# A two-layer decoder step on one core: token-wise norms, last rows flipped between down products, small products beside the query chunks and inside the last head

### What does this kernel compute?

```python
for l in range(2):
    x = x + 0.5 * _swiglu(_rmsnorm(x, norm_g[l, 0]), w_ffn_in[l, 0], w_ffn_out[l, 0])
    h = _rmsnorm(x, norm_g[l, 1])
    # l = 0: 256 channels of causal pooling beside an mLSTM (4 heads x 192)
    # l = 1: sparse attention (12 query heads x 64, 2 kv heads) beside a gated 3-tap convolution (256 channels)
    y = mixer(h)
    x = x + y
    x = x + 0.5 * _swiglu(_rmsnorm(x, norm_g[l, 2]), w_ffn_in[l, 1], w_ffn_out[l, 1])
return _rmsnorm(x, final_g), states

def _rmsnorm(x, g):
    y = x * rsqrt(mean(x * x, axis=-1) + EPS)
    return y * g
```

### What does the change do?

1. **Norms 1, 4 and 6 with tokens on partitions.** The mean is made by products in which the squares are the stationary operand and one column of 1/1024 the moving one: five tiles of tokens give a tile of 128 tokens x 5. Root and reciprocal then run over 5 columns (`rtok`). For norms 1 and 4, five products spread `rtok` over all partitions again, into PSUM (`rinv_wide`), and the multiply reads it there. A one-column root (`warm`) is issued ahead of the wait, so that the table is loaded.
2. **Output.** In FFN 3's last pass VectorE scales each finished chunk of x by the gain alone into h, and TensorE flips the first two token tiles of chunk c-2 between the down products. The factor of each token is applied when the flipped rows leave PSUM, the left half by VectorE, the right half by ScalarE; SP issues the stores.
3. **Last head.** The rows of gates and the key flips for the sample tokens go before the last head's numerators, the weights behind them; VectorE's and ScalarE's parts move too. Denominators are computed once for a head over all 128 partitions: one product for all four heads' own tokens, then two for each head. The spread of the rows gets four more products.
4. **Odd mixer.** The small products go behind chunks 3 and 6 to 11, into unused columns of those chunks' own banks; the prefix goes behind chunk 3. GpSimd no longer waits for the landing of the convolution's rows. SP's key loads get a wait for the last query chunk.
5. **win_s.** Its copy moves from the head of `pool_odd` to FFN 1, after its fourth part.

```diff
+                if f == 3:
+                    for c in range(2, NK):
+                        down(DOWN_AT[1] + c, 1, 0)
+                        for t in range(2):
+                            flip_y(pe, t, c - 2)
...
+                    if p == 1 and f == 3:
+                        dve.wait_ge(down_free, DOWN_BASE[r] + 13 + c)
+                        dve.tensor_scalar(h[:, c], x[:, c, :], gain(6, c), None, ALU.mult).then_inc(h_ready, 1)
...
+            if r in TOKEN_NORM:
+                pe.wait_ge(down_free, DOWN_BASE[r])
+                pe.matmul(ps[:, b, 0:KTILES], ident, const("zeros")[:, 0:KTILES], start=True, stop=False,
+                          skip_group_check=True)
+                for c in range(n, NK):
+                    v = sq_sum if c == n else sq[c % 2]
+                    if c == n:
+                        pe.wait_ge(acc_ready, ADDS_AT[r] + n)
+                    else:
+                        pe.wait_ge(sq_ready, NK * r + c + 1)
+                    for t in range(KTILES):
+                        w = tok_tile(t)
+                        mm = pe.matmul(ps[0:w, b, t:t + 1], v[:, 128 * t:128 * t + w], const("mean")[:, 0:1],
+                                       start=False, stop=(c == NK - 1), skip_group_check=True)
+                mm.then_inc(sq_used, 1)
+                return
...
+            if r in TOKEN_NORM:
+                act.activation(warm, const("eps"), ACT.Sqrt)
+                act.wait_ge(sq_used, r + 1)
+                act.activation(rtok, ps[:, MEAN_BANK[r], 0:KTILES], ACT.Sqrt, bias=const("eps")).then_inc(rms_ready, 1)
...
+            if r in (1, 4):
+                pe.wait_ge(rinv_ready, r + 1)
+                for t in range(KTILES):
+                    w = tok_tile(t)
+                    mm = pe.matmul(rinv_wide[:, 128 * t:128 * t + w], rtok[0:w, t:t + 1].broadcast_to([w, 128]),
+                                   ident[0:w, 0:w], start=True, stop=True)
+                mm.then_inc(rinv_spread, 1)
...
+            act.wait_ge(rinv_ready, 7)
...
+                act.activation(yt[0:w, t, 512:1024], ps[0:w, Y_BANK[t] + 1, :], ACT.Identity, scale=rtok[0:w, t:t + 1]
+                               ).then_inc(y_copied, 1)
...
+                if hd == H4 - 1:
+                    pe_decode_rows(pe)
...
+                if hd == H4 - 1:
+                    pe_decode_weights(pe)
...
+            pe.matmul(ps[:, 2, 0:H4 * TS], ones[0:TS, :], wts[0:TS].rearrange("p h t -> p (h t)"),
+                      start=True, stop=False, skip_group_check=True)
...
-                for c, a, b, e in pieces(hd):
-                    pe.matmul(ps[a:b, 2, 32 * c:32 * c + 32], ones[0:TS, 0:b - a], wts[0:TS, hd],
-                              start=True, stop=False, skip_group_check=True)
-                    for i, (ci, ai, bi, _) in enumerate(pieces(hd)):
-                        mm = pe.matmul(ps[a:b, 2, 32 * c:32 * c + 32], ones[ai:bi, 0:b - a], qna[ai:bi, ci],
-                                       start=False, stop=(i == 1), skip_group_check=True)
+                for i, (ci, ai, bi, _) in enumerate(pieces(hd)):
+                    mm = pe.matmul(ps[:, 2, 32 * hd:32 * hd + 32], ones[ai:bi, :], qna[ai:bi, ci],
+                                   start=False, stop=(i == 1), skip_group_check=True)
...
-            po.dma_start(win_s[0, :, 0:508].rearrange("b k r g d -> b k (r g d)"),
-                         state_win_kv[0, :, 4:512].rearrange("b k r g d -> b k (r g d)")).then_inc(stored, 16)
...
-            po.wait_ge(crow_stored, 32)
...
-            for s, n in ((crow_stored, 32), (conv_ready, 2), (pre_ready, 1), (kc_ready, 1), (vc_ready, 1), (table_keys_in, 16)):
+            for s, n in ((step_done, STEP_Q + 2), (crow_stored, 32), (conv_ready, 2), (pre_ready, 1), (kc_ready, 1), (vc_ready, 1), (table_keys_in, 16)):
...
+            def beside(j):
+
+                b = 2 * ((j + 1) % 4)
+                if j == 3:
+                    pe.wait_ge(cm_in, 16 * 27)
+                    for c in range(2):
+                        mm = flip(pe, ps[:, b, HALF + 16 * c:HALF + 16 * c + 16], cs_rows[0:2 * NB, 128 * c:128 * c + 128])
+                elif j == 6:
+                    for kv in range(2):
+                        mm = compress(pe, b, HALF + 32 * kv, lambda p: kvtok[:, p, 128 * kv:128 * kv + 128], 4, kv, 32)
+                elif j == 8:
+                    pe.wait_ge(pre_ready, 1)
+                    pe.matmul(ps[:, b, HALF:HALF + 32], cmp_bd[:, 0], pre_p[:, 0:32], start=True, stop=True)
+                    mm = pe.matmul(ps[:, b + 1, HALF:HALF + 128], pre_p[:, 32:160], cmp_bd[:, 1], start=True, stop=True)
+                else:
+                    at, t0 = (256, 0) if j == 7 else (256, 2) if j == 9 else (512, 0) if j == 10 else (512, 2)
+                    for t in range(2):
+                        mm = flip(pe, ps[:, b + t, HALF:HALF + 128], kvtok[:, t0 + t, at:at + 128])
+                    if t0 == 2:
+                        mm = flip(pe, ps[:, b, HALF + 128:HALF + 128 + TS], kvtok[0:TS, 4, at:at + 128])
+                return mm
+
...
+                if j == 3 or j >= 6:
+                    mm = beside(j)
...
+            pool_squares(po, 2)
+            po.wait_ge(part_done, PART + 4)
+            po.dma_start(win_s[0, :, 0:508].rearrange("b k r g d -> b k (r g d)"),
+                         state_win_kv[0, :, 4:512].rearrange("b k r g d -> b k (r g d)")).then_inc(stored, 16)
+            pool_squares(po, 3)
+            pool_squares(po, 4)
```

More of the change, by code:

```diff
@@ L652, in dve_norm @@
             dve.wait_ge(rms_ready, r + 1)
[L653 removed]
+            if r in TOKEN_NORM:
+                dve.reciprocal(rtok, rtok).then_inc(rinv_ready, 1)
+            else:
+                dve.reciprocal(rinv, rinv).then_inc(rinv_ready, 1)
             dve.wait_ge(rinv_ready, r + 1)
[L655 to L658 removed]
             if r in (1, 4):
+                dve.wait_ge(rinv_spread, (1, 4).index(r) + 1)
                 for c in range(NK + 1):
@@ L1397, in act_even @@
                     floor(hd + 1)
+                else:
+                    act_decode_rows(act)
                 act.wait_ge(cp_done, hd + 1)
@@ L2527, in _ @@
             load_ffn(sp, 3, STEP_FFN3)
+            sp_final(sp)
         @block.gpsimd
```

217 lines of the change are left out of this document (118 added, 99 removed).

### What did one profiled run look like?

One profiled execution on the slowest core, in us unless ns is written; L12 is line 12 of the kernel. 1 busy time (PEld: TensorE's weight loads), 2 busy tenths in 40 slices (PEclk: granted clock), 3 DMA queues, 4 the chain that ended last, 5 costly groups with the idle time before them and its releaser, 6 DMA issues.

```text
span 2599.3 us, 44709 instructions
## 1 busy us (share of the span) xinstructions
PE 2464.8 (95%) x18826; PEld 2284.5 (88%) x18826; DVE 1070.0 (41%) x1566; ACT 638.0 (25%) x923; POOL 379.5 (15%) x470
## 2 busy tenths in 40 slices
PE   7999998999999999999999999887887789999997
PEld 7999997998768999999999999785555569999997
DVE  5442434422434443345443342322663435442443
ACT  3211213222122221123221122232553222211212
POOL 1000002400131000001000001204775610000001
PEclk9999999998979999999999999896999989999999
DMA  5223222213023223213222322231307733223211
GB/s 180 73 73 122 65 81 84 71 64 105 10 74 130 77 70 114 83 56 111 93 81 81 98 73 92 91 100 34 98 2 212 198 95 116 95 73 118 68 62 54
DMA packets 216819, 232.31 MB, mean 89 GB/s; under 512 B 13642, under 2 KB 203515, under 8 KB 216473
## 3 DMA queue, kind: packets, MB, share of 16 engines
q1 hardware_dynamic: 205136, 199.53, 24.4%
q0 software_dynamic: 10912, 28.48, 3.6%
q10 hardware_dynamic: 624, 2.23, 0.2%
HBM read 220.89 MB, written 13.55 MB: 90 GB/s over the span
## 4 chain that ended last, share of the span: by engine, by line
PE 87%; DVE 4%; issue 3%; POOL 3%; DMA 2%; ACT 1%; POOLq 1%; SPq 0%; DVEq 0%; ACTq 0%
PE ps L363 61%; PE ps L1034 6%; PE ps L1020 5%; PE ps L1929 3%; POOL ring L1832 1%; PE ps L1136 1%; PE ps L1944 1%; DMA ring<-in_w_in_odd_dram 1%; PE ps L2025 1%; POOLq L1857 1%; PE ps L2054 1%; PE ps L1162 1%; PE ps L2036 1%; PE ps L577 1%; PE ps L1236 1%
## 5 line engine op out<-in xcount | busy, mean ns | idle before, releaser
L363 PE MATMUL ps<-h_hi,w_split 128*128 128x272 f32 x5632 | 939.7, 288 | 13.1 <-DVE h_lo L595 8.7
L363 PEld LDWEIGHTS ps<-h_hi,w_split 128*128 128x128 f32 x5632 | 797.6, 189 | 14.5 <-DVE w_split L439 8.8
L363 PE MATMUL ps<-h_lo,w_split 128*128 128x272 f32 x2816 | 584.3, 289 | 0.0
L363 PE MATMUL ps<-g_hi,w_split 128*128 128x272 f32 x2816 | 466.3, 287 | 0.0
L363 PEld LDWEIGHTS ps<-h_lo,w_split 128*128 128x128 f32 x2816 | 443.3, 189 | 0.0
L363 PEld LDWEIGHTS ps<-g_hi,w_split 128*128 128x128 f32 x2816 | 396.2, 188 | 0.0
L432 ACT CAST w_split<-ring 128x2048 fp32r<-128x2048 f32 (+2 forms) x149 | 249.3, 1673 | 363.8 <-PE ps L363 363.8
L439 DVE TENSOR_TENSOR w_split<-ring,w_split 128x2048 fp32r<-128x2048 f32 (+2 forms) x152 | 306.1, 2014 | 49.5 <-ACT w_split L432 48.9
L363 PE MATMUL ps<-g_lo,w_split 128*128 128x272 f32 x1408 | 291.3, 288 | 0.0
L479 DVE TENSOR_TENSOR ns<-ps,ns 128x544 f32<-128x544 f32 x88 | 63.8, 725 | 477.0 <-PE ps L363 476.1
L452 ACT ACTIVATE ns<-ns 128x544 f32<-128x544 f32 x88 | 58.0, 659 | 822.0 <-DVE ns L479 822.0
(11 more groups left out here) (411 smaller groups left out, 2458.3 us busy)
## 6 DMA issues: line engine op xcount, KB each, us to landing
ring<-in_w_ffn_in_dram SPq DMA_DIRECT2D x88, 1024.0 KB, 7.5
ring<-in_w_ffn_out_dram SPq DMA_DIRECT2D x48, 768.0 KB, 4.7
ring<-in_w_in_even_dram SPq DMA_DIRECT2D x13, 1024.0 KB, 5.3
pages_t<-in_cache_nsa_kv_dram SPq DMA_DIRECT2D x80, 128.0 KB, 2.2
pages_t<-in_cache_nsa_kv_dram SPq DMA_DIRECT2D x160, 64.0 KB, 3.6
ring<-in_w_ffn_out_dram SPq DMA_DIRECT2D x16, 512.0 KB, 5.4
ring<-in_w_in_odd_dram SPq DMA_DIRECT2D x8, 768.0 KB, 6.3
pages_t<-in_cache_nsa_kv_dram POOLq DMA_DIRECT2D x48, 128.0 KB, 3.7
```

The source lines that it names most:

```text
L363: mm = pe.matmul(ps[:, b + s, 0:HALF], w, v[:, HALF * s:HALF * s + HALF], start=first and q == 0, stop=last and q == 2)
```

### How long did it take before?

| | |
|---|---|
| median of 3 runs | 2611.19 us (2596.1 to 2614.03) |
| the profiled execution's own time | 2600.99 us |
| its span in the profile | 2599.3 us |
| TensorE busy | 2464.8 us, 95% |
| VectorE, ScalarE, GpSimd busy | 1070.0, 638.0, 379.5 us |
| granted TensorE clock, mean | 0.962 |

### What was predicted before the run?

TensorE, busy 95% of the span, was taken as the bound. Terms summed to 42.0 us saved: 2559 us from the profiled execution, 2569 from the median; the forecast was the middle, 2564, range 2546 to 2586.

### What happened to the run time?

The kernel now needs 1.7% less time.

The changed kernel takes 2561.0 us (median of 4 runs, 2556.2 to 2564.3) against 2608.9 for the kernel before (median of 4, 2596.1 to 2614.0): a ratio of 0.983, 95% interval 0.9805 to 0.985. A repeat of the same kernel later gave 2562.8 (5 runs) and 0.984 (0.983 to 0.986). The profiled execution took 2562.4 us with a span of 2560.4; the one before had a span of 2599.3, so the two traces to be compared differ by 38.9 us. The forecast was 2564.

What follows compares the result with a forecast made beforehand.

Steps and rivals of the forecast that it cites:

- Norm 1: First scaled chunk starts earlier through a reciprocal over five columns, with a 1.1 us spread: gain 2.4 us, 1.3 at half clock.
- Norm 4: Same shorter reciprocal, but with the spread at half clock costing 2.2 us: gain 1.1 us, between 0 and 2.2.
- Last head and decode: Denominators save 5.9 us, extra row products and possible half clock take some back: gain 2.5 us, between -2 and +6.
- win_s: Moving the 4 MB copy frees a weight load before the odd mixer's first chunk: 7.2 us wait plus 1.5 clock, 8.7.
- Odd mixer: GpSimd's first shift of the queries comes earlier behind the last chunk: gain 17.0 us, between 12 and 19, the largest term.
- The step on the convolution: In the odd mixer, GpSimd's 22.1 us convolution waited for the prefix copy; moved, it ends about 1 us behind the old chunk end.
- shifted whole: The attention loop behind the odd mixer, paced by the chain through GpSimd, moves earlier as a whole.
- Output: From the last norm's mean to the end, 12.0 us for 23.6, less 1.3 for flips: gain 10.3 us, between 8 and 12.
- (a): Rival: clock halves some 3.5 us behind each small group in chunks 6 to 10 and FFN 3; 19 us lost, 2583; chance 0.12.
- (b): Rival: half clock lasts through chunks 7 to 11 and six down products; 75 us added, 2639; chance 0.03.
- (c): Rival: the weight load before the first chunk was slow by itself, behind 27 small loads; 8.7 us lost, 2573; chance 0.08.
- (d): Rival: odd mixer's queries don't start earlier, something else ending last; 2573 with half the gain lost, 2581 with all; chance 0.11.

Runs made afterwards that it cites:

- small_late: Changed kernel with the small products of chunks 6 to 11 and their copies moved behind the last chunk, prefix kept behind chunk 3: median 2563.2 us.
- win_back: Changed kernel with only the 4 MB copy of win_s put back to the head of GpSimd's odd part, behind the small loads: 2570.8 us.

### Why was the prediction right, and where it wasn't?

**Norm 1:** 0.5 us for 2.4 (0.0 to 0.9 over the executions). The step that failed is "The spread is ten passes, 1.1 us": it took 2.64 at half clock. The ends before it were right: the mean was over 2.6 us behind its start, root and reciprocal took 0.27 and 0.19. Even the 1.3 given for half clock was too much: the spread takes 2.64 and not 2.2 there, and the mean and the hops between short instructions 0.4 more than worked out. **Norm 4:** 0.6 for 1.1, half clock as forecast, and the same 0.5 for the longer spread and its hops.

**Last head and decode:** 2.5 forecast, -0.5 in the two traces, 3.6 on the average of nine against three executions. The denominators do take 3.8 us (713.3 to 717.1) for 11.1; 5.2 were forecast, which is a slip of its own, as 18 passes at 0.30 us are 5.4, and the clock was not at half throughout (0.77 from 713 to 718). The reason given for taking less, that numerators and key products may run at half clock, was right in the mechanism; but identical code spreads over 4 us here, and the single pair of profiles could not have decided the term.

**win_s:** 8.7 forecast as 7.2 for the wait and 1.5 for the clock; 7.7 and 1.6 measured with the part alone, 9.1 and 2.6 with the part undone. In FFN 1 the copy held one load back for 22.5 us, inside the 15 to 30 forecast, and TensorE did not wait for it.

**Odd mixer:** 17.0 forecast, 18.5 measured (stage b without win_s's share). The step on the convolution was right. The step that was mis-sized is "first scores of the compressed branch, 16 passes, 3.9 us at half clock": they ran at full clock (1.84 us), and the first shift comes 5.3 us behind the last flips where about 7 had been worked out. The loop behind it was to be "shifted whole": within the 5.7 us by which it differs from one execution to the next.

**Output:** 10.3 forecast, 10.3 measured, in a stage that repeats within 0.1 us. Counted from 0.8 us behind the last addition's start, where the mean began before, the first tile comes at 4.7 (forecast 4.4), the end at 12.1 (12.0), the stores take 7.5 (7.6), and the flips among the down products cost 1.2 (1.3).

**Rivals.** (a) and (b), a clock that drops behind each small group, did not come: the stretches through chunks 3 to 11 and through the last down products show 1.00. With small products between dense ones it stayed there; with them gathered, in small_late, it fell to 0.54. (c) fell by win_back, (d) by the first shift.

**Sum:** 42.0 forecast, 38.9 in the two traces. The norms and the decode gave 5.4 us less than forecast in these traces, win_s and the odd mixer 2.1 more. The forecast of 2564 went halfway between the profiled execution and the median of before; the medians of the kernels differ by 48 us in the first comparison and 42 in the repeat, and the 2561 lies between the two answers, 2559 and 2569. That 2564 and 2561 are as close as 3 us is partly luck: the mechanism of the two large terms, and of the output, was right, but the misses of the small ones cancel in part, and the medians of the kernel before alone differ by 4 us from group to group.

The Trainium skill's rule on VectorE (VectorE: DVE Perf Modes, section "The TRN2 errata": a PSUM source costs some 62 cycles more) would have made the sum 1.0 us smaller. The scalings took 1.47 us a pair with the PSUM operand and 1.48 without: here it cost nothing.

### What carries over to other kernels?

Look for the engine whose long work waits for a tiny input: two flips and one small copy, moved eight chunks up, freed 12.8 us of GpSimd's time from the path. Put small products one group at a time between dense ones, where they ran at full clock here; gathered at the stage's end they cost 5.6 us. A shorter chain of small instructions is worth what its clock leaves of it: the 3.4 us saved on a norm's reciprocal came out as 0.5, and over the whole program not even that is shown.

### What did the runs show of the hardware?

The same instructions of TensorE, from the first product behind norm 1 to the third head's key products, took 245 to 257 us in fourteen executions: in two executions the granted clock was 1.00 through all of 616 to 636, in others down to 0.57. The difference, 12 us, is not in the code, and it is worth more than most terms of this change.

In norm 1 the clock fell 1.7 to 3.6 us behind the mean's start in the eight executions with column products and nothing added, 2.7 us with a dense product of 272 columns ahead of each of them, and 6.3 to 6.7 us in the four with the wide mean, although there TensorE was idle from 2.1 us on (worked out from the granted clock of the stretches). An idle TensorE did not lose it as soon as one that worked on columns; why the dense products among these don't count for more is not settled.

A copy of 4 MB from DRAM to DRAM took 23 to 25 us wherever it was issued, and each time held back one weight load issued behind it: 22.6 us in the odd mixer before, 24.0 in win_back, 22.5 in FFN 1, where such loads otherwise land in 4 to 8 us.

In a loop of flips of 96 rows and columns, two full-sized products for every four flips ended half clock 7 us or more sooner, and cost as much as they gave.
